# Turning a memory inside the post-norms, and dividing attention probabilities before they are turned

### Which function is being tuned?

```python
# first block
out = softmax(q k^T * 64**-0.5 - slope * dist, causal) @ v            # 8 heads of 64
m = sigmoid(g_pool) * (pool @ w_branch_pool) + sigmoid(g_attn) * (out @ w_branch_attn)
h = h + rmsnorm(m @ w_out, norm_mix_post)                             # post-norm 1
h = h + rmsnorm(square(relu(rmsnorm(h, g) @ w_up)) @ w_down, norm_mlp_post)   # post-norm 2
# second block, for l in range(2):
x = x + 0.5 * swiglu(rmsnorm(x, g_ffn1[l]), ...)
y_att = softmax(q k^T * 64**-0.5 + c_i - c_j, causal) @ v             # 8 heads of 64
y = concat([rmsnorm(zb * conv(zc * zv), g_conv), rmsnorm(y_att, g_att)])
x = x + y @ w_mix_out
k, v = split(rmsnorm(mem, g_mem[l]) @ w_xkv)                          # the same mem in both layers
x = x + cross_attention(rmsnorm(x, g_xattn[l]), k, v) @ w_xo
x = x + 0.5 * swiglu(rmsnorm(x, g_ffn2[l]), ...)
```

### What does the change do?

1. The memory is loaded a second time in the first block and turned by TensorE in two halves, one in each post-norm, into two PSUM banks, which ScalarE copies to SBUF. It is written to DRAM as it stands and loaded back in the second layer. The mixer takes it from SBUF and turns nothing. Fillers fall from five to three per post-norm.
2. The probabilities are divided by their sums on VectorE before TensorE turns them. The turn of the inverse row, its copy and the multiplication after the values go; the values are rounded straight from PSUM.
3. VectorE's weight rest that stood between the maxima and the reciprocal stands behind the division.
4. The first half of the pooling branch's product runs before the values of the last pair and waits for the third gate only; the turn of the gated sum goes quarter by quarter.

```diff
-WARM_X, WARM_FIRST, WARM_NORM = 4, 2, 5
+WARM_X, WARM_FIRST, WARM_NORM = 4, 2, 3
...
@@ TensorE
+                if by_half:
+                    for half in range(2):
+                        if half == 1 and between is not None:
+                            between()
+                        for t in range(TOK):
+                            o = ps[:, base + 2 * half + t, :]
+                            for k in range(2):
+                                xh, xl = xs(k, t)
+                                mm(o, xh, wh[:, k, half, :], start and k == 0, False)
+                                mm(o, xh, wl[:, k, half, :], False, False)
+                                last = mm(o, xl, wh[:, k, half, :], False, False)
...
+            def turn_mem(half):
+
+                if half == 0:
+                    pe.wait_ge(mem_in, 32)
+                for k in range(4 * half, 4 * half + 4):
+                    for t in range(TOK):
+                        last = nc.tensor.transpose(ps[:, 2 + (k % 4) // 2, (k % 2) * S + t * P:(k % 2) * S + (t + 1) * P],
+                                                   mem_tok[:, t, k * P:(k + 1) * P], ident)
+                last.then_inc(mem_T, 1)
...
             def values(hp):
 
-                for t in range(TOK):
-                    nc.tensor.transpose(ps[:, 7, S + t * P:S + (t + 1) * P], pair_inv[:, t * P:(t + 1) * P], ident)
...
-                    pe.wait_ge(b_act.sem, b_act.upto(f"exp{hp}"))
+                    pe.wait_ge(b_dve.sem, BB(f"pn{hp}"))
                     prob_turn(hp).then_inc(b_pe.sem, b_pe.one(f"PT{hp}"))
 
-            pe.wait_ge(b_dve.sem, BB("gate3"))
+            pe.wait_ge(b_dve.sem, BB("gate2"))
...
-            tall(0, 16, 0, 0, True, False, sT_hi, sT_lo, between=values3)
+            tall(0, 16, 0, 0, True, False, sT_hi, sT_lo, between=values3, by_half=True)
...
-            turn(m_tok, (0, 1, 2, 3), wait=lambda k: pe.wait_ge(b_dve.sem, BB("mh0" if k < 4 else "mh1")))
+            for q in range(4):
+                pe.wait_ge(b_dve.sem, BB(f"mh{q}"))
+                turn_part(m_tok, (0, 1, 2, 3), q // TOK, q % TOK, (0, 4))
...
+            turn_mem(0)
             warm(WARM_NORM)
-            turn_res(U, 0)
+            turn_res(U, 0, 1)
...
             down1(0, c0 + 30, 0, 7, SQ_TILE[2], stop=True)
+            turn_mem(1)
             warm(WARM_NORM)
...
-                pe.wait_ge(mem_in, l * 16 + 32)
-
-                def mem_wait(k):
-                    if k == 2:
-                        wait_act("zb")
-                    elif k == 6:
-                        wait_dve("O1")
-                turn(mem_tok, (6, 2, 3, 7), wait=mem_wait)
                 tl = turns_before(l, 2)
...
@@ ScalarE
+            def keep_mem(half):
+
+                act.wait_ge(mem_T, half + 1)
+                for a in range(2):
+                    last = nc.scalar.activation(mem_tok[:, a, half * 512:half * 512 + 512], ps[:, 2 + a, :], copy)
+                last.then_inc(mem_ready, 1)
...
+                if l:
+                    act.wait_ge(mem_saved, 16)
+                    act.dma_start(mem_tok, mem_kept).then_inc(mem_in, 16)
                 ffn(0, B1_UNITS)
+                if l == 0:
+                    act.wait_ge(mem_ready, 2)
+                    act.dma_start(mem_kept, mem_tok).then_inc(mem_saved, 16)
...
+                def values_in(hp):
 
                     wait_pe(f"PV{hp}")
                     did(turned_values(hp, colsL[:, L_ATT:L_ATT + 4]), f"oT_hi{hp}")
+                    did(nc.scalar.activation(osq[:, hp, :], ps[:, 7, 0:S], square), f"osq{hp}")
...
@@ VectorE
+            def divided(hp):
+
+                for e in range(2):
+                    h = 2 * hp + e
+                    for t, (o0, nk) in enumerate(((0, P), (P, S))):
+                        pr = Pb[:, 2 * (hp % 2) + e, o0:o0 + nk]
+                        last = nc.vector.tensor_scalar(pr, pr, rinv[:, 8 * t + h:8 * t + h + 1], None, mul)
+                return last
...
                 did(masked(0), "soft0")
-                unit(11)
                 wait_act("exp0")
                 did(inverse_sums(0), "rinv0")
                 wait_own("rinv0")
-                did(inverse_wide(0), "rb0")
+                did(divided(0), "pn0")
+                unit(11)
                 wait_pe("PT0")
                 did(probs_T(0), "PT0")
                 unit(12)
```

More of the change, by code:

```diff
@@ L72 @@
          "PV2", "S3", "PT3", "PV3"]
[L73 to L77, removed]
+B1_ACT = ["p", "ypT_hi", "v", "exp0", "oT_hi0", "exp1", "oT_hi1", "exp2", "oT_hi2", "exp3",
+          "sig0", "sig1", "sig2", "sig3", "oT_hi3"]
@@ L78 @@
+B1_DVE = ["yT", "qT", "ypT_lo", "kT", "soft0", "rinv0", "pn0", "gate0", "PT0", "soft1", "rinv1", "pn1", "oT_lo0", "gate1", "PT1",
+          "soft2", "rinv2", "pn2", "oT_lo1", "gate2", "PT2", "soft3", "rinv3", "pn3", "oT_lo2", "gate3", "PT3", "oT_lo3",
+          "m1", "m2q0", "mh0", "m2q1", "mh1", "m2q2", "mh2", "m2q3", "mh3", "postmixa", "postmixb", "postmlpa", "postmlpb"]
 L_PE = ["S0", "PT0", "PV0", "S1", "PT1", "PV1", "S2", "PT2", "PV2", "S3", "PT3", "PV3", "ssq",
         "XQ2", "SX0", "SX1", "SX2", "PX0", "SX3", "PX1", "PX2", "PX3"]
-L_ACT = ["fexp", "fln", "v", "cT_hi", "zc", "exp0", "R0", "exp1", "oT_hi0", "zb", "R1", "exp2", "oT_hi1", "R2", "exp3", "oT_hi2",
-         "yc_hi", "ysq", "R3", "oT_hi3", "osq", "k_hi", "V1", "v_hi", "xq_hi0", "xq_hi1", "xq_hi2",
+L_ACT = ["fexp", "fln", "v", "cT_hi", "zc", "exp0", "oT_hi0", "osq0", "exp1", "oT_hi1", "osq1", "exp2", "zb", "oT_hi2", "osq2", "exp3",
+         "yc_hi", "ysq", "oT_hi3", "osq3", "k_hi", "V1", "v_hi", "xq_hi0", "xq_hi1", "xq_hi2",
@@ L82 @@
          "xexp0", "xexp1", "PX0", "xexp2", "PX1", "xexp3", "PX2", "PX3"]
[L83 to L86, removed]
+L_DVE = ["inv_sq", "qT", "bcol", "kT", "f_lo", "f_hi", "f", "fabs", "logf", "cum", "cT", "pad", "soft0", "rinv0", "pn0", "PT0",
+         "zcs", "u", "soft1", "rinv1", "pn1", "oT_lo0", "PT1", "soft2", "rinv2", "pn2", "oT_lo1", "PT2", "cv0", "KT0",
+         "soft3", "rinv3", "pn3", "oT_lo2", "zbs", "cv1", "PT3", "cv2", "y", "ycT_lo", "KT1", "oT_lo3", "ysum", "osum", "V0", "k_lo",
+         "ssq", "v_lo", "resconv", "xq_lo0", "xq_lo1", "xq_lo2",
@@ L155, in program @@
         rinv = sb("rinv", [P, 16])
-        pair_inv = sb("pair_inv", [P, S])
         bcol = sb("bcol", [P, 1])
@@ L186, in program @@
             PTb[:, i // 2, (i % 2) * S:(i % 2) * S + S] for i in range(8))
-        o_pair, ysq = (a.rearrange("p t n -> p (t n)").rearrange("p (c n) -> p c n", c=4) for a in (q_tok, k_tok))
+        ysq = k_tok.rearrange("p t n -> p (t n)").rearrange("p (c n) -> p c n", c=4)
         osq = scratch[:].rearrange("p (c n) -> p c n", c=4)
@@ L214, in program @@
         ps = ctx.enter_context(nc.psum_tensor("ps", [P, 8, 512], F32))
+        mem_kept = nc.dram_tensor("mem_kept", (P, TOK, D), F32).ap()
         unit_landed = [sem(f"unit_landed{s}") for s in range(RING)]
@@ L236, in program @@
         post_rstd = sem("post_rstd")
+        mem_T, mem_ready, mem_saved = sem("mem_T"), sem("mem_ready"), sem("mem_saved")
         cols_ready = sem("cols_ready")
@@ L278, in turns_before, with turned_by, mem_pair @@
             return l * PER_LAYER_TURN + (3 + i) * BT
+        def turned_by(before):
+            return before - BT * sum(before > turns_before(l, 2) for l in range(LAYERS))
+        def mem_pair(b):
+            return mem_tok[:, b % 2, (b // 2) * 512:(b // 2) * 512 + 512].rearrange("p (k n) -> p k n", k=2)
         def quarter_of(l, i, q):
@@ L422, in wide, with tall @@
                 last.then_inc(unit_used, 1)
-            def tall(r3, c, k0, base, start, stop, hi, lo, tiles=None, between=None):
+            def tall(r3, c, k0, base, start, stop, hi, lo, tiles=None, between=None, by_half=False):
                 pe.wait_ge(unit_lo, upto_unit(r3, c))
@@ L450, in tall @@
                     return
+                if by_half:
[9 more added lines that the diff above has]
+                                last = mm(o, xl, wh[:, k, half, :], False, False)
+                    last.then_inc(unit_used, 1)
+                    return
                 for k in range(2):
-                    if k == 1 and between is not None:
-                        between()
                     for t in range(TOK):
@@ L577, in turn, with turn_part, turn_res @@
                         last.then_inc(turn_T, 1)
-            def turn_res(banks, before):
+            def turn_part(src, banks, half, t, ks):
+                for k in range(4 * half + ks[0], 4 * half + ks[1]):
+                    last = nc.tensor.transpose(ps[:, banks[k // 2], (k % 2) * S + t * P:(k % 2) * S + (t + 1) * P],
+                                               src[:, t, k * P:(k + 1) * P], ident)
+                    if t == 1 and k % 2 == 1:
+                        last.then_inc(turn_T, 1)
+            def turn_res(banks, before, post=None):
                 for half in range(2):
                     for t in range(TOK):
```

(158 more changed lines are left out.)

### What does the profiler show before the change?

The page is one execution under the profiler, slowest core; times in us unless marked ns, Lnnn a source line. Parts: engine busy times, 40 slices in busy tenths (PEclk is TensorE's granted clock), DMA queues, the critical chain, the costliest instruction groups (busy, mean ns, idle before and its releaser), DMA issues.

```text
span 1520.4 us, 21980 instructions
## 1 busy us (share of the span) xinstructions
PE 1508.1 (99%) x8754; PEld 1322.1 (87%) x8754; DVE 992.7 (65%) x1029; ACT 771.6 (51%) x865; POOL 51.8 (3%) x80
## 2 busy tenths in 40 slices
PE   9999999999999999999999999999999999999998
PEld 8878888888888899989888888888899989888886
DVE  5566766657666665877566667666666786576656
ACT  5555544446444454646554446444446554464444
POOL 0210100001000000000100001000000000000000
PEclk9999999999999999999999999999999999999999
DMA  9545455555555454353455555555555354355553
GB/s 384 186 162 186 164 188 190 190 193 194 193 193 181 178 205 170 124 194 139 159 184 191 185 193 197 202 181 193 194 178 203 131 179 169 111 194 193 185 194 119
DMA packets 39662, 279.45 MB, mean 184 GB/s; under 512 B 4400, under 2 KB 4656, under 8 KB 6320
## 3 DMA queue, kind: packets, MB, share of 16 engines
q1 hardware_dynamic: 38736, 275.01, 50.4%
q10 hardware_dynamic: 864, 3.55, 0.7%
HBM read 277.49 MB, written 1.05 MB: 183 GB/s over the span
## 4 chain that ended last, share of the span: by engine, by line
PE 97%; DVE 1%; ACT 1%; DMA 0%; issue 0%; POOL 0%; POOLq 0%; DVEq 0%; ACTq 0%
PE ps L374 94%; PE ps L574 1%; PE ps L585 1%; PE ps L608 0%; DMA cst<-consts_in 0%; DVE w_lo L1402 0%; PE ps L913 0%; ACT w_hi L965 0%; DVE Pb L1573 0%; PE ps L615 0%; DVE PTb L1570 0%; DVE res L1701 0%; PE ps L564 0%; PE ps L633 0%; ACT xT L975 0%
## 5 line engine op out<-in xcount | busy, mean ns | idle before, releaser
L1402 DVE TENSOR_TENSOR w_lo<-raw,w_hi 128x2048 fp32r<-128x2048 f32 x252 | 576.4, 2291 | 282.4 <-ACT w_hi L965 281.8
L965 ACT ACTIVATE w_hi<-raw 128x2048 fp32r<-128x2048 f32 x253 | 484.5, 1915 | 334.7 <-PE ps L374 323.1
L374 PE MATMUL ps<-xT,w_hi 128*128 128x512 f32 (+1 forms) x3016 | 649.7, 342 | 0.0
L374 PEld LDWEIGHTS ps<-xT,w_hi 128*128 128x128 f32 x3016 | 513.5, 190 | 58.6 <-issue 0.2
L374 PE MATMUL ps<-xT,w_lo 128*128 128x256 f32 x2304 | 406.1, 283 | 0.0
L374 PEld LDWEIGHTS ps<-xT,w_lo 128*128 128x128 f32 x2304 | 345.7, 191 | 12.3
L374 PE MATMUL ps<-w_hi,sT_hi 128*128 128x512 f32 x576 | 185.6, 391 | 0.8 <-DVE Vx L1536 0.8
L374 PE MATMUL ps<-w_lo,sT_hi 128*128 128x512 f32 x576 | 184.9, 390 | 0.0
L374 PE MATMUL ps<-w_hi,sT_lo 128*128 128x512 f32 x576 | 184.7, 389 | 0.0
L374 PE MATMUL ps<-w_hi,xT 128*128 128x512 f32 x576 | 173.4, 392 | 0.7 <-ACT w_hi L1054 0.7
L374 PEld LDWEIGHTS ps<-w_hi,xT 128*128 128x128 f32 x576 | 107.5, 188 | 25.4 <-ACT w_hi L1054 1.8
(11 more groups left out here) (195 smaller groups left out, 890.4 us busy)
## 6 DMA issues: line engine op xcount, KB each, us to landing
raw<-stream_in SPq DMA_DIRECT2D x255, 1024.0 KB, 4.8
kTx<-mem_in ACTq DMA_DIRECT2D x2, 1024.0 KB, 4.8
res<-x_in SPq DMA_DIRECT2D x2, 512.0 KB, 5.0
raw<-stream_in SPq DMA_DIRECT2D x2, 512.0 KB, 6.8
kTx<-mem_in SPq DMA_DIRECT2D x1, 1024.0 KB, 9.1
cu<-gate_bias_in SPq DMA_DIRECT2D x1, 1024.0 KB, 12.9
qk_tok<-post_gain_in ACTq DMA_DIRECT2D x1, 1024.0 KB, 4.7
cst<-consts_in SPq DMA_DIRECT2D x1, 512.0 KB, 7.1
```

Source lines behind the costliest of these rows:

```text
L374: return nc.tensor.matmul(bank_ap, lh, rh, start=start, stop=stop)
L965: nc.scalar.activation(w_hi[:, slot(c), 0:width], raw[:, slot(c), 0:width], copy).then_inc(unit_hi, 1)
L1402: nc.vector.tensor_tensor(w_lo[:, slot(c), :], raw[:, slot(c), :], w_hi[:, slot(c), :].bitcast(F32), sub).then_inc(unit_lo, 1)
```

### How fast was the old version?

| | |
|---|---|
| median of 3 runs | 1522.22 us (1522.17 to 1523.02) |
| the profiled execution | 1522.25 us, its span 1520.4 us, mean granted clock 0.998 |
| busy: TensorE, VectorE, ScalarE, GpSimd | 1508.1, 992.7, 771.6, 51.8 us |
| TensorE's share of the chain that ended last | 97%, 94% in the products' line L374 |
| TensorE's named waits, all together | 4.6 us in 7 waits, the longest 1.1 us |
| turn of the first pair's probabilities in layer 0 (L608) | starts at 586.19 us |
| last product before post-norm 1 ends; first updated half of the residual | 160.88 us; 163.46 us |

### What was predicted before the run?

The prediction took TensorE, busy 99% of the span, to bound the kernel. Its terms, 2.7 + 3.8 + 0.5 + 0.5 - 1.0 - 0.3 = 6.2 us less, gave 1516.0 us, range 1514.4 to 1518.2.

### Did it help?

About level: a run takes 0.42% less time than it did.

The changed kernel takes 1516.07 us, the median of 6 runs (1516.00 to 1516.25), against 1522.28 us (6 runs, 1522.17 to 1523.02) for the kernel before: 6.2 us less, a ratio of 0.9958 with a 95% interval of 0.9948 to 0.9969. The profiled execution took 1516.00 us; its span is 1514.2 us, at a mean granted clock of 0.999.

A forecast was written before the change was run, and what follows sets the result against it.

The forecast's parts named there:

- TensorE bounds the kernel: Whole kernel: TensorE is busy 99% of the span, so an instruction taken from its queue is worth its full spacing.
- Turns of the inverse row: Attention's 12 head pairs: inverse sums no longer turned on TensorE, 0.22 us a pair, 2.7 us less.
- The memory's turns: Mixer of each layer: memory turned once in the post-norms instead, two turns of 1.90 us go, 3.8 us less.
- The new turns in the post-norms cost nothing: Post-norms: TensorE only runs filler until the residual's first updated half; two fewer fillers pay for eight transposes.
- Finer order before w_out: Turn ahead of w_out: 4 transposes instead of 8 behind the last product, about 0.5 us of 1.09 us saved.
- The gate ahead of the branch product: Branch product: no wait for the last gate (1.42 us on VectorE), but soon for copied probabilities; perhaps 0.5 us stays.
- Division ahead of the turn: Each layer's first pair: division ends near 586.7, TensorE wants it at 586.19; new wait 0.5 us, 1.0 us in all.
- 0.3 us set aside for a second late pair: Other pairs: 0.3 to 1 us of slack reckoned; one tight one may fail, so 0.3 us more time allowed.
- The other side: All 12 pairs: division holds TensorE up by 0.8 us, weight rests come late too, about 1523.5 us; no separate chance given.

### Why was the prediction right, and which of its terms were off?

The time was forecast as 1516.0 us with a range of 1514.4 to 1518.2, and came out as 1516.07. The main cause of the gain is that TensorE's queue is the kernel's length, and 56 transposes left it where nothing hid them: 24 of the inverse rows in 12 pairs, and 32 of the memory in the two mixers, of which 16 came back in the post-norms, inside a wait. Two idle transposes put back into each pair, with no work for another engine, cost 2.87 us in the trace and took the kernel from 1516.07 to 1519.37 us. The memory turned in the mixer again cost 3.46 us in the trace and took it to 1519.74 us. (The traces compare the stretch from the first pair's turn to the head of the last feed-forward, 1251.23 us in the changed kernel.) Together that is 6.3 us; the other terms about cancel.

- **TensorE bounds the kernel, so an instruction counts with its spacing.** Right. VectorE is busy 3.7 us more than before, and the kernel is 6.2 us shorter; idle transposes alone, with no other engine's work changed, gave back their spacing.
- **Turns of the inverse row: 2.7 us forecast from 0.22 us a pair.** Right: 0.22 to 0.25 us a pair, 2.7 us in all by the two traces and 2.87 us by the idle transposes. (12 times 0.22 is 2.64, which the forecast put as 2.7.)
- **The memory's turns: 3.8 us forecast from 1.90 us a layer.** The mechanism is right, the size a little too large: 1.7 us a layer, 3.4 us by the two traces and 3.46 us by the run with the memory back in the mixer. The turn does take 1.90 us of the chain, but the products on its two sides take 0.20 us less with it between them (13.38 instead of 13.58 us). The step that was off is reading the length of a piece in the chain as the whole of what its removal gives. Why the neighbours gain 0.2 us wasn't tested.
- **The new turns in the post-norms cost nothing.** Right. From the end of the last product to the first whole half of the residual it is 2.58 us in both kernels. With none of the fillers beside the turns the kernel took 1516.30 us, with five instead of three 1516.83 us: the turns and three fillers fit into the wait, and two fillers more, 0.86 us of work, fit only in part, at a cost of 0.37 us in each post-norm.
- **Finer order before w_out: 0.5 us forecast.** Too large. The last part of the turn is 4 transposes (0.66 us) instead of 8 (1.09 us), 0.43 us less, but the products behind it started only 0.16 us sooner (136.78 instead of 138.79 us, when 1.85 us had been gained before). By the kernel's code the first of them waits for VectorE's rest of the turned values, which VectorE starts at 135.95 us, when it has made the last sum, and needs 0.68 us for its first part. The eight transposes had covered that time, the four do not. The profile names no releaser there, so this is the likely cause and no run shows it.
- **The gate ahead of the branch product: 0.5 us forecast.** Too small: 1.85 us were gained up to the gated sum's turn, 0.9 of it by the four pairs, so 0.9 us here. Before, the branch product started 1.67 us after the turn of the last pair's probabilities (111.45 to 113.12 us), held up by the gate; now its first half starts 0.57 us after it (110.76 to 111.33 us). Of these 1.1 us TensorE loses about 0.25 again, until the copied probabilities are there and the values start at 114.43 us. The copy ends no sooner than it did (114.38 against 114.34 us), but the half product takes up nearly all the time until then. VectorE's division lies in the chain ahead of that copy and may have a share in the 0.25 us; no run separates it. With the wait for the last gate put back alone the kernel took 1519.37 us (1518.11 to 1519.90): in the new order the gate comes later than before (113.51 against 113.06 us) and TensorE sooner, so not waiting for it is worth 2 us and more there. What was saved against the kernel before is the smaller 0.9 us.
- **Division ahead of the turn: a new wait of 0.5 us in each layer, 1.0 us.** Right in place and size: 0.54 and 0.53 us, at the first pair of both layers. ScalarE rounds a unit for 1.91 us, loads the table of the exponential for 1.28 us and needs 1.88 us for the exponentials; VectorE divides for 1.02 us, just past the moment when TensorE wants the probabilities. With the exponentials ahead of that round the kernel took 1515.11 us (1.01 us less in the trace), and the wait was gone. The Trainium skill, "ScalarE: Activation LUTs", section "What ACT_TABLE_LOAD costs", measured about 1283 ns for the load itself; the trace's 1.28 us agrees.
- **0.3 us set aside for a second late pair.** Not needed: the profile names no wait for the division at the other pairs' turns, and their spacing is the products' own (13.58 us in both layers).
- **The other side, a division that holds TensorE up in all 12 pairs by 0.8 us, 1523.5 us in all.** It did in 2 of 12, by half a microsecond. Its sum was off too: 12 waits of 0.8 us are 9.6 us, which with the savings of 7.5 us gives about 1524.3 us.

So the sum was right within 0.1 us partly by luck, because its errors cancel: 0.4 too much for the memory and 0.3 too much for the finer order, against 0.4 too little for the gate and 0.3 set aside in vain.

### What carries over to other kernels?

Where one engine's instructions are the whole chain, price a change by the spacing of the instructions that leave its queue, and give helpers' work to the others as long as its result is there in time. Work that no stage needs soon goes into the waits that the engine has anyway, in place of its fillers, up to the length of the wait. When a step is put ahead of a hand-over, look first at the hand-over with the longest chain ahead of it: here the one with a table load and a weight round in it was the only one that came late, and changing the order of the two on ScalarE took the wait away.

### What did the runs show of the hardware that was not expected?

A wait of 1.99 us on TensorE was followed by some 3 us at a granted clock of 0.50 (1.2 GHz), with 512-column matmuls 0.43 instead of 0.23 us apart, and the kernel with that wait ran between 1518.11 and 1519.90 us, where the others spread about 1 us or less. The cause of that spread is not shown, as one execution alone has a trace. Gaps of 0.85 us in the kernel before and 0.82 us in the one without fillers left the clock at 1.00. The Trainium skill, "TensorE: Matmul & The Clock Gate", section "What's actually happening", names the same two levels, 1.2 and 2.4 GHz, with the lower one for an idle array. The trace agrees on the two levels, at 0.50 behind the wait and 1.00 in the stretch before it. In that execution a wait of 2 us cost 3.7 us, nearly twice its length, so an order that avoids such a wait can be worth more than the wait alone shows.
